# First attention: two maps' weights joined in the transposes by a diagonal matrix, instead of by VectorE

**Trace summary.** One profiled execution on the slowest core, in us unless ns is written; L12 is line 12 of the kernel. 1 busy time (PEld: TensorE's weight loads), 2 busy tenths in 40 slices (PEclk: granted clock), 3 DMA queues, 4 the chain that ended last, 5 costly groups with the idle time before them and its releaser, 6 DMA issues. The chain is left out here.

```text
span 1817.0 us, 24698 instructions
## 1 busy us (share of the span) xinstructions
PE 1752.2 (96%) x9850; PEld 971.7 (53%) x9850; DVE 748.2 (41%) x1591; ACT 555.0 (31%) x1121; POOL 153.8 (8%) x194
## 2 busy tenths in 40 slices
PE   8999988999999899999989999999999999999998
PEld 3443455465544444555474444577745644566663
DVE  2344477132511221333223315477624337566642
ACT  2111477123101111333223212355412233444420
POOL 0310000001111010111100014000000001100000
PEclk9999999989999999999999999999999999999999
DMA  8664688439999999999971222000110012100001
GB/s 282 229 223 185 94 163 117 165 124 393 417 416 416 415 416 417 418 417 419 409 286 47 93 93 93 1 2 1 36 73 35 24 41 74 43 1 2 2 24 47
DMA packets 94594, 324.86 MB, mean 179 GB/s; under 512 B 12792, under 2 KB 31224, under 8 KB 69392
## 3 DMA queue, kind: packets, MB, share of 16 engines
q1 hardware_dynamic: 80624, 302.55, 45.7%
q10 hardware_dynamic: 8656, 12.32, 2.0%
q0 software_dynamic: 5200, 8.41, 1.3%
HBM read 317.58 MB, written 14.30 MB: 183 GB/s over the span
## 5 line engine op out<-in xcount | busy, mean ns | idle before, releaser
L2228 PE MATMUL tail_ps<-arena 128*128 128x512 f32 x488 | 213.3, 592 | 0.0
L1138 PE MATMUL mix_ps<-arena 128*64 128x256 f32 x1568 | 181.8, 385 | 8.3 <-DMA arena<-in_w 5.8
L1014 PE MATMUL mix_ps<-arena,side 128*128 128x512 f32 x384 | 171.1, 603 | 1.2 <-DMA arena<-in_w_in 0.6
L500 DVE TENSOR_SCALAR_CACHE_REDUCE arena<-tail_ps 128x768 f32<-128x768 f32 x128 | 117.5, 955 | 114.2 <-PE tail_ps L358 69.8
L2228 PEld LDWEIGHTS tail_ps<-arena 128*128 128x128 f32 x488 | 91.8, 190 | 110.3 <-issue 109.9
L1138 PEld LDWEIGHTS mix_ps<-arena 128*64 128x64 f32 x1568 | 110.3, 138 | 70.3 <-issue 11.8
L1150 PE MATMUL mix_ps<-arena 128*64 128x512 f32 x512 | 116.9, 598 | 18.9 <-DMA arena<-in_w 18.3
L1014 PEld LDWEIGHTS mix_ps<-arena,side 128*128 128x128 f32 x384 | 72.7, 192 | 97.4 <-issue 94.9
L2228 PE MATMUL tail_ps<-arena,side 128*128 128x512 f32 (+2 forms) x328 | 123.6, 535 | 0.0
L587 ACT ACTIVATE arena<-arena,tail_small 128x768 f32<-128x768 f32 x128 | 118.0, 926 | 6.4 <-DVE arena L500 6.4
L377 PE MATMUL tail_ps<-first,arena 128*128 128x128 f32 x768 | 97.9, 277 | 0.5 <-ACT arena L587 0.5
(11 more groups left out here) (411 smaller groups left out, 2458.5 us busy)
## 6 DMA issues: line engine op xcount, KB each, us to landing
arena<-in_w SPq DMA_DIRECT2D x81, 2048.0 KB, 18.3
arena<-in_l_w_mod SPq DMA_DIRECT2D x16, 1024.0 KB, 6.5
arena<-in_l_w_in SPq DMA_DIRECT2D x16, 1024.0 KB, 7.2
sixth<-in_w SPq DMA_DIRECT2D x15, 1024.0 KB
sixth<-in_w SPq DMA_DIRECT2D x15, 896.0 KB
arena<-in_w_in SPq DMA_DIRECT2D x12, 1024.0 KB, 9.2
arena<-in_l_w_mod SPq DMA_DIRECT2D x16, 512.0 KB, 6.1
residual<-bias_blocks SPq DMA_DIRECT2D x32, 224.0 KB, 12.2
```

The source lines that it names most:

```text
L500: dve.tensor_scalar(self.rows_of(n, x), self.scores_of(n, x), -1.0, None, ALU.mult, ALU.min, accum_out=nm[:, b, x:x + 1]).then_inc(s["maxe ...
L1014: last = pe.matmul(ps[:, u % 4], oT[:, k, t * P:(t + 1) * P], weights.slot(W_IN[n, k // 4], 4, 512)[:, k % 4], start=(k == 0), stop=(k == ...
L1138: last = pe.matmul(out[h * CAP:(h + 1) * CAP, 0:H2], x, block_of(k, h), start=(k == 0), stop=(k == DK - 1))
L2228: last = pe.matmul(out, lhs(k), rhs(k), start=(k == 0), stop=(k == K - 1))
```

**Starting point.**

- time, median of 3 runs: 1813.12 us (1813.02 to 1815.79)
- the profiled execution's own time: 1818.79 us
- its span: 1817.0 us
- TensorE busy: 1752.2 us (96%)
- VectorE busy: 748.2 us (41%)
- ScalarE busy: 555.0 us (31%)
- mean granted TensorE clock: 0.993 of full speed

**Reference program.**

```
a1 = softmax(q1 @ k1.T)          # 512 x 512, one head
a2 = softmax(q2 @ k2.T)
o  = (a1 - lam * a2) @ v         # v: 512 x 128
```

**Change tried.** VectorE no longer combines the maps. It writes a diagonal matrix, the identity times the row's ratio, 128x128, into a two-deep buffer laid in a region that is free at that time. TensorE makes each transposed block from two products accumulated in PSUM: a block of map 0 with the identity, and the same block of map 1 with the diagonal. Before VectorE overwrites a diagonal it waits for the transposes of the unit two before. The exponentials, the copies of the transposed blocks and the value products stay as they are, and so do the other attentions.

```diff
+        def weights_combined(n):
+
+            pe.wait_ge(s["combined"], n + 1)
+            for j, tiles in enumerate(self.weight_pieces(n)):
+                bank = take(("weights", n, j))
+                for z, (_, kt) in enumerate(tiles):
+                    for x, by in enumerate((m["ident"], self.mem["diag"][:, n % 2])):
+                        ins = pe.matmul(Tp[:, bank, z * P:(z + 1) * P], pr[:, n % self.PRB, x, kt * P:(kt + 1) * P], by, start=(x == 0), stop=(x == 1))
+                ins.then_inc(s["turned"], 1)
+
         def weights(n):
-            if self.combine is None:
-                pe.wait_ge(s["exped"], (n + 1) * L)
-            else:
-                pe.wait_ge(s["combined"], n + 1)
+            if self.combine is not None:
+                weights_combined(n)
+                return
+            pe.wait_ge(s["exped"], (n + 1) * L)
...
         def combined(n):
             og_b, z = self.slot(n)
-            k = (units[n][3] - units[n][2]) * P
             dve.wait_ge(s["exped"], (n + 1) * L)
             chain(dve.reciprocal(rc[:, og_b, z, :], sm[:, og_b, z, :]))
             chain(dve.scalar_tensor_tensor(out=ratio[:, n % 2:n % 2 + 1], in0=rc[:, og_b, z, 1:2], scalar=self.combine, in1=sm[:, og_b, z, 0:1],
                                            op0=ALU.mult, op1=ALU.mult))
-            dve.scalar_tensor_tensor(out=pr[:, n % PRB, 0, 0:k], in0=pr[:, n % PRB, 1, 0:k], scalar=ratio[:, n % 2:n % 2 + 1],
-                                     in1=pr[:, n % PRB, 0, 0:k], op0=ALU.mult, op1=ALU.add).then_inc(s["combined"], 1)
+            if n >= 2:
+                last = ("weights", n - 2, len(self.weight_pieces(n - 2)) - 1)
+                dve.wait_ge(s["turned"], ring[last][0] + 1)
+            dve.tensor_scalar(self.mem["diag"][:, n % 2], self.m["ident"], ratio[:, n % 2:n % 2 + 1], None, ALU.mult).then_inc(s["combined"], 1)
...
-                                                  wide=None),
+                                                  wide=None, diag=view(tabs_w, 0, 2, P)),
```

**Outcome.** The kernel now needs 0.9% more time.

| | before | after |
|---|---|---|
| time, median | 1813.53 us (4 runs, 1813.02 to 1815.79) | 1830.67 us (4 runs, 1827.16 to 1832.75) |
| ratio | | 1.009, 95% interval 1.0072 to 1.0108 |
| the profiled execution's own time | 1818.79 us | 1827.16 us |
| its span | 1817.0 us | 1825.4 us |
| TensorE busy | 1752.2 us | 1766.5 us |

The change costs 17.1 us of the median. The one of after is also the fastest of its four runs, 3.5 us under their median.

What follows compares the result with a forecast made beforehand. The prediction took TensorE as the bound in the first attention: 1.46 us more passes less 0.15 us from VectorE's earlier finish, net 1.3 us a unit, times 16 is 21 us, all passed on, giving 1834 us, range 1828 to 1839.

Steps and rivals of the forecast that it cites:

- TensorE is the bound of the steady unit: First attention, 2.54 us unit: TensorE has hardly a gap and sets the pace, with VectorE just behind.
- A product is two passes at 0.122 us, a transpose is one; twelve more cost 1.46 us: First attention, TensorE: a unit has 16 passes where it had 4, adding 1.46 us.
- VectorE's earlier finish is worth 0.15 us in every unit: First attention: without the 0.75 us combination TensorE begins a unit at most about 0.2 us earlier, 0.15 counted.
- The net of a steady unit, times 16: First attention: net 1.3 us more on each of sixteen units, 21 us in all.
- VectorE and ScalarE fall off the path: First attention: these engines, with some 2.4 us of work a unit, no longer set the time, so all the cost shows.
- Later stages pass the delay on: After the first attention: expert weight loads, held back by the second attention's end, move along with the 21 us delay.
- The strongest rival: Experts: weight loads start as early as before and 27 us of waits swallow the 21 us, 1813 us; within 0.2%: 0.03.

**Why the prediction was right, and which of its terms were off.**

The forecast was 1834 us, 1828 to 1839; 1830.67 us was measured, 17.1 us more than before where 20.9 were forecast. The main cause of the slowdown is TensorE's work in the first attention: eight ordinary float32 products a unit in place of four transposes, 1.88 us in place of 0.50, on an engine that had no gap in a steady unit. A unit is one head and one tile of 128 queries; there are sixteen. The stage, from its first score to its last value product, went from 49.6 to 67.1 us.

- *TensorE is the bound of the steady unit.* Right. With VectorE relieved and TensorE's transposes left at four (map 1 left out of the result) the steady unit stayed at 2.54 us. With VectorE's combination done as well as the new products, it stayed at 3.93 us.
- *A product is two passes at 0.122 us, a transpose is one; twelve more cost 1.46 us.* A pass of the prediction is one record of the trace. The count is right, the price a little high: the unit grew by 1.39 us. The slope is 0.111 us a record: with eight more records a unit, from four further products with the identity that the later ones overwrite, the stage grew by another 14.3 us. Four transposes turned into plain products with the identity, the combination kept, took 0.99 us instead of 0.50 and made the stage 5.8 us longer. So about a third of the cost comes merely from giving up the transpose, and the rest from the second product. Accumulating adds nothing that shows: a record took 0.124 us in those plain products and 0.117 us in the accumulated pairs. "Ensure logical transpose operations use transpose, as opposed to a standard matmul" is the advice of the Trainium skill, in "Perfetto Trace Analysis", section Transposes; that run agrees, 0.25 us a block against 0.12. The Trainium skill's page "FP8 and Floating Point Precision", TensorE Precision Notes, gives four passes through the array for true FP32. An estimate from that page, if each pass takes one column a cycle, is 4 x 128 columns at 2.4 GHz = 0.213 us a product. The trace agrees, with one product every 0.22 us at a granted clock of 1.00; such a product is two records there, so a record is not one of the page's passes.
- *VectorE's earlier finish is worth 0.15 us in every unit.* This step missed. With VectorE relieved and TensorE's work left as it was, the stage was 2.3 us shorter, near the 16 x 0.15 = 2.4 us of the prediction, but that is luck. In a steady unit the earlier finish is worth nothing: TensorE's score group takes 1.06 us from its start to the next group's start before (227.46 to 228.52) and after (229.03 to 230.09). The bracket that named VectorE as releaser, 0.76 us of idle time of the weight load, was no room to gain: the changed kernel shows the same 0.76, put down to issue, in the first line here.

```profile
230.08 0.30 PEld L376 LDWEIGHTS mix_ps<-first,arena 128*128 128x128 f32 x2 [0.76 <-issue]
```

- *The net of a steady unit, times 16.* This is the step that made the forecast 3.8 us too high. The net of 1.3 us was near the steady unit's 1.39, but not all units are steady. From start to start of the value products, the fourteen distances that the trace shows grew by 1.31 to 1.40 us in eight places and by less in six: 0.91 at the first, 1.03 after each of two changes of head, and 0.93, 0.37 and 1.01 at the last three. At the changes of head and at the end TensorE had stood waiting for VectorE, and the new products fill that time. In the kernel before, at the end of the stage:

```profile
245.98 0.66 PE L377 MATMUL mix_ps<-first,arena 128*128 128x128 f32 x4 [0.84 <-DVE arena L515]
246.48 1.06 PE L394 MATMUL mix_ps<-arena 128*128 128x128 f32 x8
...
248.29 0.66 PE L377 MATMUL mix_ps<-first,arena 128*128 128x128 f32 x4 [0.76 <-DVE arena L515]
```

  and at a change of head, for VectorE's copy of the turned queries and keys:

```profile
236.32 1.13 PE L365 MATMUL mix_ps<-arena 64*128 64x512 f32 x4 [0.25 <-DVE arena L208]
```

  14 x 1.39 = 19.5 us, but the fourteen grew by 16.2 together: these places save 3.3. From the first score to the first value product it was 1.3 us more, though the products of two units lie in it, 2.8 us by the same price; with that the stage's 17.5 us is complete. The kernel with VectorE's relief alone shows part of the same room from the other side: its stage is 2.3 us shorter, none of it in steady units.
- *VectorE and ScalarE fall off the path.* Right in steady units, where VectorE now waits 2.0 us for the scores. With the old load put back on VectorE the stage was 2.0 us longer, at the changes of head and the end; the whole kernel's time, 1831.15 us, cannot be told from the changed kernel's.
- *Later stages pass the delay on.* Right in the main. Between the changed kernel and the one with 14.3 us more in the first attention every later stage is the same within 0.1 us (experts 503.5 and 503.6 us). The strongest rival, the experts' waits of 27 us swallowing the delay, did not happen: they were 23.6 us after. A small part may be swallowed. Of the 3.2 us by which the experts' stage was shorter than in the one profile before (506.7), some may be the change's doing or chance; the kernel with plain products for the transposes and the one with the relief alone, which have little or no delay, had 503.9 and 505.0. The waits there that ended with a transfer of weights point the same way: 24.1 us before, 23.0 with the plain products and 22.8 with the relief alone, but 20.4 after the change and 19.2 in each of the two kernels built on it. The medians put a bound on it. Over the kernel before, as measured beside each, the changed kernel took 17.1 us more, the one with VectorE's load put back 18.7 and the one with eight more records 30.3, where the stage had grown by 17.5, 19.5 and 31.8 us. So about 1.5 us at most seems to be taken back later. That small term stays open.

**What to carry to other kernels.**

A transposing product with the identity or a diagonal is arithmetic and is paid as such: here 0.22 to 0.25 us a 128x128 block in float32 against 0.12 for a transpose, so joining two maps that way costs nearly four times the transposes it replaces. Move work from VectorE to TensorE only where TensorE has gaps in the steady unit, and test that by the relief alone: here taking 0.46 us a unit off VectorE was worth 2.3 us in the stage, and 2.9 us of 1812 by the medians. When a steady unit's cost is multiplied out, take the first, last and changing units separately; their waits take up part of it.

**What the runs showed of the hardware that was not expected.**

TensorE's granted clock fell to half for one longer stretch in some executions of the same kernel. In the profiled execution of before, the windows' row (length, then busy time and count of PE, PEld, DVE, ACT and POOL, granted clock, DMA share, GB/s) is

```profile
380.00:396.00 16.00, 16.00 (x64) 12.53 (x64) 7.80 (x31) 2.96 (x4) 0.00 (x0) 0.57 0.62 253
```

and TensorE had been busy without a gap from 340 us on. The kernel with the products alone shows it at the same place of the program, after the second attention and ahead of the experts:

```profile
386.00:402.00 16.00, 16.00 (x65) 12.65 (x65) 7.88 (x31) 3.09 (x4) 0.00 (x0) 0.57 0.63 257
```

The changed kernel has none from 280 to 520 us. The row in the part that answers to it is

```profile
392.00:406.00 14.00, 14.00 (x99) 11.57 (x98) 8.93 (x29) 4.82 (x8) 0.00 (x0) 1.00 0.86 333
```

At 0.57 most of the stretch ran at the lower level, 1.2 GHz. The part of the program that holds it, from the last value product of the second attention to the first expert product, took 93.3 us in both kernels that show it and 87.4 or 87.5 us in the four others, so it costs 5.9 us. That is the size of the gap between the profiled execution of before (1818.79 us) and its median, and of the gap between the two groups of runs of the kernel with the products alone, but that they are the same thing is not shown. Of an unprofiled run only the mean clock is on record. In the kernel with the products alone it was 0.993 or 0.994 in the upper group and 0.995 or 0.996 in the lower. Among the 14 runs of the kernel before, the three above 1817 us had 0.992 to 0.995 and the others 0.994 to 0.998, which overlap. What sets the stretch off was not tested. A difference of two single profiles can thus be 6 us wrong for a change of 17; a stage that doesn't hold the stretch can be compared.
